# The last additions, the final norm and the store by token tile and half, inside the expert block

### What is the reference?

```python
def expert_choice_ffn(h, w_router, w_gate, w_up, w_down):
    ...
    top_val, top_idx = lax.top_k(affinity.transpose(0, 2, 1), cap)
    xe = jax.vmap(lambda hb, ib: hb[ib])(h, top_idx)
    act = jax.nn.silu(jnp.einsum('becd,edf->becf', xe, w_gate)) * jnp.einsum('becd,edf->becf', xe, w_up)
    ye = jnp.einsum('becf,efd->becd', act, w_down) * top_val[..., None].astype(h.dtype)
    return jax.vmap(lambda yb, ib: jnp.zeros((s, d), yb.dtype).at[ib.reshape(-1)].add(yb.reshape(-1, d)))(ye, top_idx)
...
        x = x + expert_choice_ffn(rms_norm_3(x, norm_ffn_g[l]), w_router[l], w_exp_gate[l], w_exp_up[l], w_exp_down[l])
    return rms_norm_3(x, norm_final_g)
```

### Which lines change?

The block of the experts takes the end of the program in. The gain is loaded at its start, into a free part of `chan`. The products on the way back go by token tile first and by half second, for every expert, and each counts by itself. The copy of half 0 of an expert's result waits for the down products of half 0 alone. After the last expert, VectorE makes four additions of 512 columns, each behind its product; ScalarE takes the squares of each half, with the root of a table loaded ahead (Sqrt in place of Ln and Exp); VectorE scales a token tile when its root is there, and SyncE stores each token tile by itself (512 KB). The blocks of the norm and of the store are gone.

```diff
--- before.py
+++ after.py
@@ -3116,7 +3116,7 @@
     return tiles + [rows_down(j) for j in range(EFF // TILE)]
 
 
-def expert_choice(k, tiles):
+def expert_choice(k, tiles, out):
 
     nc = k.nc
     tok = k.tok
@@ -3206,7 +3206,18 @@
     way_ready, way_used = k.sem("way_back_ready"), k.sem("way_back_used")
     silu, hidden, turned, act_ready = k.sem("silu"), k.sem("hidden"), k.sem("turned"), k.sem("act_ready")
     y_copied = [k.sem("y_copied0"), k.sem("y_copied1")]
-    zeroed = k.sem("zeroed")
+    zeroed, first_half = k.sem("zeroed"), k.sem("first_half_of_result")
+    stored = k.sem("stored")
+    p0, v0, a0 = k.starts()
+
+    GAIN, ADDED, STATS, NORMED = 16 * (k.count["loads"] + 1), v0, a0, v0 + 2 * TT
+    gain = k.chan[:, :, :].rearrange("p c s -> p (c s)")[:, EXP * S:EXP * S + D]
+    st = MergeStats(k)
+    out_rows = out.rearrange("b (t p) d -> t p (b d)", p=P)
+
+    def ways_added(engine, t, h):
+
+        engine.wait_ge(way_used, 2 * TT * (EXP - 1) + 2 * t + h + 1)
...
@@ -3218,12 +3229,17 @@
     with nc.Block() as block:
         @block.sync
         def _(sp):
+            sp.dma_start(gain, k.ins["norm_final_g_3"].partition_broadcast(P)).then_inc(k.loads, 16)
             with sp.Fori(0, EXP - 1) as e:
                 for q in range(RING, n_tiles + RING):
                     u, turn_of_ring = q % RING, q // RING
                     load(sp, e if q < n_tiles else e + 1, q % n_tiles, e * first + (base[u] + 1 + turn_of_ring))
             for q in range(RING, n_tiles):
                 load(sp, EXP - 1, q, (EXP - 1) * first + base[q % RING] + 1 + q // RING)
+            for t in range(TT):
+                sp.wait_ge(k.vectors, NORMED + t + 1)
+                sp.dma_start(out_rows[t], k.x[:, t, :]).then_inc(stored, 16)
+            sp.wait_ge(stored, 16 * TT)
 
         @block.gpsimd
         def _(pool):
@@ -3238,7 +3254,7 @@
             with pool.Fori(1, EXP) as e:
                 pool.wait_ge(k.tile_done[u], e * first + (base[u] + 1))
                 nc.gpsimd.tensor_copy(xe, xeT[:, :, bass.ds(e * CAP, CAP)]).then_inc(xe_ready, 1)
-                pool.wait_ge(way_used, e)
+                pool.wait_ge(way_used, e * (2 * TT))
                 nc.gpsimd.tensor_copy(way, back[:, bass.ds(e, 1), :].rearrange("p e s -> p (e s)")).then_inc(way_ready, 1)
 
         @block.tensor
@@ -3324,6 +3340,8 @@
                         for i in range(4):
                             last = nc.tensor.matmul(k.ps[32 * i:32 * i + 32, Y + h, :], act_t[:, i, j, :],
                                                     slot(q, D)[:, i, h * BANK:(h + 1) * BANK], start=j == 0, stop=j == NJ - 1)
+                        if (j, h) == (NJ - 1, 0):
+                            last.then_inc(first_half, 1)
                     last.then_inc(k.tile_done[q % RING], 1)
                     if opening:
                         spread_ways(2 * j)
@@ -3331,12 +3349,12 @@
                 if opening:
                     clear_sums()
                 pe.wait_ge(way_ready, e + 1)
-                for h in range(2):
-                    pe.wait_ge(y_copied[h], e + 2)
-                    for t in range(TT):
-                        last = nc.tensor.matmul(k.ps[:, 2 * t + h, :], way[:, t * P:(t + 1) * P], y[:, h * BANK:(h + 1) * BANK],
-                                                start=False, stop=True, skip_group_check=True)
-                last.then_inc(way_used, 1)
+                for t in range(TT):
+                    for h in range(2):
+                        if t == 0:
+                            pe.wait_ge(y_copied[h], e + 2)
+                        nc.tensor.matmul(k.ps[:, 2 * t + h, :], way[:, t * P:(t + 1) * P], y[:, h * BANK:(h + 1) * BANK],
+                                         start=False, stop=True, skip_group_check=True).then_inc(way_used, 1)
             expert(0, True)
             with pe.Fori(1, EXP) as e:
                 expert(e, False)
@@ -3361,7 +3379,7 @@
                 nc.scalar.copy(act_t.rearrange("p i j n -> p (i j n)"), k.ps[:, TURNED, :]).then_inc(act_ready, 1)
 
             def result(e):
-                tile_is_done(act, e, last_down)
+                act.wait_ge(first_half, e + 1)
                 nc.scalar.copy(y[:, 0:BANK], k.ps[:, Y, :]).then_inc(y_copied[0], 1)
             for c in (1, 3, 5):
                 gathered_tokens(c)
@@ -3375,6 +3393,14 @@
                 gate(e)
                 down(e)
                 result(e)
+            k.achain(nc.scalar.activation(st.half[:, 7:8], k.const("eps"), ACT.Sqrt))
+            for t in range(TT):
+                for h in range(2):
+                    act.wait_ge(k.vectors, ADDED + 2 * t + h + 1)
+                    k.achain(nc.scalar.activation(k.ps[:, GATE, :], k.x[:, t, h * BANK:(h + 1) * BANK], ACT.Square, accum_out=st.sums[:, 2 * t + h:2 * t + h + 1]))
+                    if h == 0:
+                        half_scalar(k, st, t)
+                root_scalar(k, st, t).then_inc(k.activations, 1)
 
         @block.vector
         def _(dve):
@@ -3412,9 +3438,16 @@
             with dve.Fori(1, EXP) as e:
                 up(e)
                 result(e)
-            dve.wait_ge(way_used, EXP)
             for t in range(TT):
-                nc.vector.tensor_tensor(k.x[:, t, :], k.x[:, t, :], k.ps[:, 2 * t:2 * t + 2, :].rearrange("p b n -> p (b n)"), ALU.add)
+                for h in range(2):
+                    ways_added(dve, t, h)
+                    cols = slice(h * BANK, (h + 1) * BANK)
+                    nc.vector.tensor_tensor(k.x[:, t, cols], k.x[:, t, cols], k.ps[:, 2 * t + h, :], ALU.add).then_inc(k.vectors, 1)
+            dve.wait_ge(k.loads, GAIN)
+            for t in range(TT):
+                dve.wait_ge(k.activations, STATS + t + 1)
+                k.vchain(nc.vector.reciprocal(st.rstd[:, t:t + 1], st.root[:, t:t + 1]))
+                nc.vector.scalar_tensor_tensor(out=k.x[:, t, :], in0=k.x[:, t, :], scalar=st.rstd[:, t:t + 1], in1=gain, op0=ALU.mult, op1=ALU.mult).then_inc(k.vectors, 1)
     for u in range(RING):
         k.tiles[u] += first * EXP
 
...
@@ -3469,48 +3502,7 @@
     group_norm_and_attentions(k, s, fill, k.xn, m.loads)
     tiles = expert_tiles(k)
     third_merge(k, m, [(u, k.tiles[u], k.slot(u, TILE).rearrange("p c n -> p (c n)"), tiles[u](0)) for u in (5, 2, 0, 3, 1, 4)])
-    expert_choice(k, tiles)
-    norm_rows(k, k.ins["norm_final_g_3"])
-
-
-def norm_rows(k, gain_row):
-
-    nc = k.nc
-    s = Scratch(k)
-    gain = s.take(D)
-    squares = s.take(TT * D).rearrange("p (t n) -> p t n", t=TT)
-    sums, rstd = k.stat[:, 0:2], k.stat[:, 2:4]
-    p0, v0, a0 = k.starts()
-    with nc.Block() as block:
-        @block.sync
-        def _(sp):
-            sp.dma_start(gain, gain_row.partition_broadcast(P)).then_inc(k.loads, 16)
-
-        @block.scalar
-        def _(act):
-            for t in range(TT):
-                last = nc.scalar.activation(squares[:, t, :], k.x[:, t, :], ACT.Square, accum_out=sums[:, t:t + 1])
-            k.achain(last)
-            k.achain(nc.scalar.activation(rstd, sums, ACT.Ln, bias=k.const("eps"), scale=1.0 / D))
-            nc.scalar.activation(rstd, rstd, ACT.Exp, scale=-0.5).then_inc(k.activations, 1)
-
-        @block.vector
-        def _(dve):
-            dve.wait_ge(k.activations, a0 + 1)
-            dve.wait_ge(k.loads, 16 * (k.count["loads"] + 1))
-            for t in range(TT):
-                nc.vector.scalar_tensor_tensor(out=k.x[:, t, :], in0=k.x[:, t, :], scalar=rstd[:, t:t + 1], in1=gain, op0=ALU.mult, op1=ALU.mult)
-    k.advance(activations=1, loads=1)
-
-
-def store(k, out):
-    nc = k.nc
-    stored = k.sem("stored")
-    with nc.Block() as block:
-        @block.sync
-        def _(sp):
-            sp.dma_start(out.rearrange("b (t p) d -> p (b t) d", p=P), k.x[:, :, :]).then_inc(stored, 16)
-            sp.wait_ge(stored, 16)
+    expert_choice(k, tiles, out)
 
 
 def program(nc, x, ins, out):
...
```

More of the change, by code:

```diff
@@ L3451, in memory_values, with third_layer @@
     return k.xs[:, 0, 2 * S:4 * S].rearrange("p (t n) -> p t n", t=TT)
-def third_layer(k, stream):
+def third_layer(k, stream, out):
     w = k.ins["w_in_3"]
@@ L3521, in program @@
         third = second_layer(k, second)
-        third_layer(k, third)
-        store(k, out)
+        third_layer(k, third, out)
 def kernel(**inputs):
```

### Where does the old version spend its time?

How to read it: one execution, slowest core, us unless ns; L and a number is a source line. 1 busy time by engine, 2 the same in 40 slices (tenths; PEclk the granted TensorE clock), 3 DMA queues, 4 the chain that set the end, 5 groups by cost and what they waited for, 6 DMA issues and landing times. The chain is left out here.

```text
span 2180.7 us, 25384 instructions
## 1 busy us (share of the span) xinstructions
PE 1739.8 (80%) x11090; PEld 1037.9 (48%) x11090; DVE 401.2 (18%) x702; ACT 292.3 (13%) x473; POOL 26.2 (1%) x42
## 2 busy tenths in 40 slices
PE   3999999999999999988899795656656665566664
PEld 1866875788588647878787441111111111111111
DVE  0224521232200012455443210000000000000001
ACT  1140303232100012230230110000000000000001
POOL 0000000000000000000100000000000000000000
PEclk9999999999999999999899798888887878877777
DMA  9242261343564323301435399999999999999996
GB/s 342 103 154 78 78 250 53 116 155 135 178 208 154 106 87 127 134 13 48 118 106 232 149 428 428 428 429 429 428 429 428 429 428 429 429 428 428 428 429 258
DMA packets 119703, 558.07 MB, mean 256 GB/s; under 512 B 15496, under 2 KB 50253, under 8 KB 94925
## 3 DMA queue, kind: packets, MB, share of 16 engines
q1 hardware_dynamic: 115493, 545.61, 62.7%
q10 hardware_dynamic: 4136, 11.36, 1.4%
HBM read 555.90 MB, written 1.05 MB: 255 GB/s over the span
## 5 line engine op out<-in xcount | busy, mean ns | idle before, releaser
L3305 PE MATMUL ps<-ring,xn 128*32 128x512 f32 x2048 | 316.1, 749 | 201.2 <-DMA ring<-in_w_exp_up 103.4
L3305 PEld LDWEIGHTS ps<-ring,xn 128*32 128x32 f32 x2048 | 61.9, 124 | 442.9 <-DMA ring<-in_w_exp_up 169.6
L3325 PE MATMUL ps<-ring,hT 128*32 128x512 f32 x1024 | 175.8, 822 | 103.2 <-DMA ring<-in_w_exp_down 95.7
L483 PE MATMUL ps<-hT,ring 128*128 128x256 f32 x1072 | 237.1, 383 | 2.0 <-PEq L2171 1.0
L483 PEld LDWEIGHTS ps<-hT,ring 128*128 128x128 f32 x1072 | 205.7, 192 | 32.3 <-issue 3.9
L1011 PE MATMUL ps<-hT,ring 128*128 128x256 f32 x768 | 179.0, 383 | 0.0
L2099 PE MATMUL ps<-hT,ring 128*128 128x256 f32 x704 | 155.1, 384 | 1.8 <-PEq L854 1.8
L1011 PEld LDWEIGHTS ps<-hT,ring 128*128 128x128 f32 x768 | 141.2, 190 | 19.8 <-issue 1.7
L2099 PEld LDWEIGHTS ps<-hT,ring 128*128 128x128 f32 x704 | 135.7, 193 | 21.0 <-issue 2.1
L3325 PEld LDWEIGHTS ps<-ring,hT 128*32 128x32 f32 x1024 | 32.5, 131 | 226.8 <-DMA ring<-in_w_exp_down 164.6
L3393 DVE TENSOR_TENSOR hT<-hT,ps 128x512 f32<-128x512 f32 x16 | 11.0, 688 | 569.9 <-PE ps L3305 564.9
(11 more groups left out here) (536 smaller groups left out, 1441.8 us busy)
## 6 DMA issues: line engine op xcount, KB each, us to landing
ring<-in_w_exp_up SPq DMA_DIRECT2D x64, 2048.0 KB, 26.1
ring<-in_w_exp_gate SPq DMA_DIRECT2D x64, 2048.0 KB, 25.6
ring<-in_w_exp_down SPq DMA_DIRECT2D x64, 2048.0 KB, 26.0
ring<-in_w_in SPq DMA_DIRECT2D x28, 2048.0 KB, 7.8
ring<-in_w_ffn_in SPq DMA_DIRECT2D x11, 2048.0 KB, 8.8
ring<-in_w_ada SPq DMA_DIRECT2D x6, 2048.0 KB, 15.6
ring<-in_w_in SPq DMA_DIRECT2D x6, 1536.0 KB, 6.7
ring<-in_w_out SPq DMA_DIRECT2D x4, 2048.0 KB, 12.5
```

The source lines that it names most:

```text
L483: last = nc.tensor.matmul(k.ps[:, 2 * slot + n // 2, (n % 2) * S:(n % 2 + 1) * S], wt[:, c, n * P:(n + 1) * P], src[:, c, 0:S], start=c == ...
L3305: last = nc.tensor.matmul(k.ps[32 * j:32 * j + 32, bank, :], xe[:, 2 * n + cc, :], slot(q, EFF)[:, cc, j * TILE:(j + 1) * TILE], start=n = ...
L3325: last = nc.tensor.matmul(k.ps[32 * i:32 * i + 32, Y + h, :], act_t[:, i, j, :], slot(q, D)[:, i, h * BANK:(h + 1) * BANK], start=j == 0, ...
```

### What were the times without the change?

| what | value |
|---|---|
| measured time, median of 3 | 2181.3 us (2181.08 to 2185.56) |
| profiled execution, its time and its span | 2182.44 us, 2180.7 us |
| TensorE busy | 1739.8 us, 80% |
| VectorE busy, ScalarE busy | 401.2 us, 292.3 us |
| granted clock of TensorE, mean | 0.903 |
| HBM read | 555.90 MB |
| weight tile of the experts, issue to landing, median | 26.0 us |
| down products of a tile, 16 records, at 2152.70 and at 2157.55 | 1.92 us, 3.47 us |
| last copies of `y`, half 0 on ScalarE, half 1 on VectorE, both from 2161.10 | 0.59 us, 0.69 us |
| squares of 1024 columns on ScalarE, the sum's read behind them | 1.06 us, 0.19 us |
| table loads of ScalarE in the last norm, from 2170.38 and 2171.99 | 1.28 us each |
| 128x1 steps of ScalarE in earlier norms (L713, L718) | 295 ns, 294 ns |
| expert stage in the 40 slices of the span | 428 to 429 GB/s from slice 24 on |

### What happened to the run time?

The kernel needs nearly the same time, 0.39% less.

| | before | after |
|---|---|---|
| measured time, median of 9 each | 2182.78 us (2181.08 to 2190.87) | 2176.63 us (2172.32 to 2179.37) |
| ratio of after to before, 95% interval | | 0.9961 (0.9952 to 0.9971) |
| span of the profiled execution | 2180.7 us | 2174.8 us |
| tail: start of the last down products to the end of the span | 23.15 us | 14.15 us |
| stream: first refill issued to the last down products | 915.16 us | 915.03 us |

The ratio says 8.5 us less on 2182.78, between 6.3 and 10.5. The medians lie 6.2 apart. The tail, which is worked out from the rows (2180.7 - 2157.55 and 2174.8 - 2160.65), became 9.0 us shorter. The span shrank by only 5.9: the profiled execution reached the expert block 3.25 us later, in code that the change doesn't touch, and the stream gave 0.13 back.

A forecast was written before the change was run, and what follows sets the result against it. The prediction took the expert stage as bound by its weight stream, so only the tail gains: 7.2 us up to the scaling plus 1.1 for the store, 8.3, less 0.4 held back, giving 2173.4 us, range 2171.6 to 2176.2.

The forecast's parts named there:

- the stream wouldn't change: Expert stage: weight tiles land at unchanged times, about every 4.9 us, and the last products still end at 2161.0.
- the gain's 512 KB fit into an empty queue: Start of the expert block: the gain goes out between 1230.1 and the first refill at 1242.4, so nothing is charged.
- a stream 1% slower: Expert stage: other release times and added increments shift the stream's rate, costing 9 us, giving 2182; slower had chance 0.02.
- The start of the way back: After the last down products: half 0 is copied during half 1's products, so it comes near 2161.05 instead of 2161.83.
- The last addition: Tail: each add of 512 columns, estimated 0.69 us, follows its product; the last ends near 2165.4 instead of 2167.9.
- the root of tile 1: ScalarE's chain in the final norm: squares of tile 1 run until 2166.95, its root is there at 2167.25.
- the end of the scaling: Final norm: the reciprocal and 1.24 us of scaling end at 2168.8 against 2176.0, a gain of 7.2 us.
- The last store: End of the kernel: it carries 512 KB, so 1.1 us come off the 4.46 from issue to the end.
- The 0.4 held back for semaphore steps: Whole change: 0.4 us kept back from the summed gain of 8.3 for semaphore steps that couldn't be read.
- the sum: Tail: the expected gain of 8.3 us, 7.2 up to the end of scaling plus 1.1 for the last store.
- the bulk: Tail up to the scaling: most of the 7.2 us gained comes from two table loads, the block's border and whole-row squares.
- A low clock in the last products: Last products: a milder miss, costing up to 3.3 us; 16 down records took 1.92 and 3.47 in this stage.

### Why was the prediction right, and where it was off?

**The outcome and its cause.** Forecast was 2173.4 us from 2181.3, 7.9 us or 0.36% less. Measured were 0.9961 of the time before, 0.39% less, 0.9952 to 0.9971. The main cause is a shorter serial end. From the start of the last down products to the end of the span (the tail) it took 23.15 us before and 14.15 after, 9.0 less, while the stream of weights ahead of it took 915.16 and 915.03. Of the 9.0, 0.79 lie ahead of the products on the way back and 8.21 behind their start (18.87 us before, 10.66 after). No single part carries it. The pieces, by kernels that did or undid one, each from the start of the way back to the end where nothing else is said:

| part | what it is worth | from |
|---|---|---|
| root's table and gain loaded ahead | 2.68 us | put alone into the kernel before: 16.19 instead of 18.87 |
| each addition behind its own product | 2.61 us | undone: 13.27 instead of 10.66 |
| two stores of 512 KB instead of one | 1.40 us | undone: 12.06 instead of 10.66 |
| the rest, 8.21 - 6.69 = 1.52 us | one scaling of 1.28 behind the last root instead of two (2.48), 1.20; the step from the last scaling to the issue of the store, 0.03 instead of 0.24, 0.21; 0.1 not placed | read from the two traces, not run by itself |
| copy of half 0 behind its own products | 0.86 us, ahead of the way back | undone: the way back started 4.43 instead of 3.49 us behind the start of the last down products, of which 0.08 is these products' own length |

The copy's part came out as 0.79, since the last down products took 3.56 us after the change and 3.47 before. The new order of the products on the way back, by token tile first, wasn't run by itself.

**What the stream does.** The prediction held that the stream wouldn't change, and that the gain's 512 KB fit into an empty queue at the start of the block. Both held: the gain landed 7.7 us before the first refill was issued, and the queue moved 428 to 429 GB/s in the windows from 1260 us to 2150 us in both traces. The way it might have ended slower, a stream 1% slower, didn't occur.

**The chain at the end.** The start of the way back was put 0.8 us earlier and came 0.79 earlier. The last addition was to end 7.85 us behind the start of the last down products (2165.4 - 2157.55) and ended 7.96 behind it; the root of tile 1 was put at 9.70 and came at 9.59; the end of the scaling at 11.25, and it came at 11.11.

**The step that was too small: the store.** The last store, of 512 KB, was credited with 1.1 us against the 4.46 from issue to end of the whole store. It took 3.0, 1.46 less, and with one store put back the end came 1.40 later. The 0.4 held back for semaphore steps wasn't needed either. So the tail gained 9.0 where the sum gave 8.3 and the forecast 7.9. Of the 0.7 beyond the sum, 0.36 are the store, 0.21 the step from the last scaling to its issue (0.24 before, 0.03 after), which the sum left as it was, and 0.14 a scaling that ended sooner. By the Trainium skill, page "DMA: Bandwidth & Descriptors", section "Anatomy of one DMA — SWDGE (gpsimd) path", a transfer costs a fixed part of about 2.0 us plus its bytes at 436 GB/s, a fit made for transfers that GpSimd issues; that would be an estimate of 3.2 us for 512 KB and 4.4 for 1024 KB. Here, issued by SyncE, 2.6 and 4.0 were measured from issue to landing, so halving the transfer saved 1.4 where that fit gives 1.2, and from the two an estimate of the fixed part here is 1.2 us (2.6 - 1.4).

**The step that named the wrong bulk.** The prediction said that of the 7.2 us up to the scaling, two table loads, the block's border and whole-row squares were the bulk, and charged nothing for the gain's transfer. It cost nothing indeed, but its early load also has a worth that was missed. With the root's table ahead alone, the stretch from the products on the way back to the end became 1.76 us shorter, and VectorE waited for the gain 0.9 us beyond the root; only with the gain loaded early as well did it become 2.68 shorter. And the additions behind their own products, which start ScalarE's unbroken chain 2.6 us earlier, are worth as much as both loads; the sum had them, as a last addition that ends at 2165.4 instead of 2167.9, but not among the bulk. Whole-row squares had no large part. The timeline of the kernel before:

```profile
2168.17 1.06 ACT L3492 ACTIVATE ring<-x 128x1024 f32<-128x1024 f32 x1 [6.49 <-PEq L3218]
...
2170.17 0.19 ACT L3492 ACTIVATION_READ_ACCUMULATOR ring<-x 128x1 f32 x1
2170.38 1.28 ACT L3494 ACT_TABLE_LOAD   x1
2171.67 0.29 ACT L3494 ACTIVATE stat<-stat,constants 128x2 f32<-128x2 f32 x1
2171.99 1.28 ACT L3495 ACT_TABLE_LOAD   x1
2173.28 0.20 ACT L3495 ACTIVATE stat<-stat 128x2 f32<-128x2 f32 x1
```

The squares of both tiles took 2.19 us in one go (2168.17 to 2170.36), and in halves, with their scalar steps, 4.15 (2166.09 to 2170.24). Halves cost ScalarE more and win by starting early. The block's border between the additions and the squares was 0.28 (2167.89 to 2168.17).

**On the table loads.** They took 1.28 us each in every trace. The Trainium skill, page "ScalarE: Activation LUTs", section "What ACT_TABLE_LOAD costs", has 1283 ns for the load, and the traces agree with it. It adds a drain of some 1380 ns to each switch to a different set. The measurement decides here: in the last norm before, ScalarE had 0.01 to 0.03 us between a load and its neighbours (squares to 2170.36, load 2170.38 to 2171.66, function at 2171.67), and no drain of that length stands in this end.

**The absolute time.** The median of nine after, 2176.63, lies 0.4 above the range's top of 2176.2, though the ratio times 2181.3 gives 2172.8, well inside. What the prediction left out is the scatter ahead of the expert block: the first work of the expert block came at 1230.1 before, 1231.6 and 1231.8 in two kernels built on it, 1233.4 after, and 1230.4 to 1233.7 in four runs of kernels built on that. The kernel before was itself measured at 2182.78 in nine executions, 1.5 above the 2181.3 of the first three. The range was drawn for the change's terms alone, from one set of three.

**The clock.** A low clock in the last products was named as a miss of up to 3.3 us, a figure whose terms weren't given. The last down products met it before and after alike (3.47 and 3.56 us for 16 records, against 1.92 at the higher level), so it cancels there. The products on the way back ran at 1.00 in both (3.67 and 3.74), and that was in part luck: in the profiled execution after the change the granted clock was 0.50 up to 2164.0 and 1.00 behind it, and they started at 2164.14. With only the copy of half 0 put behind all down products, the clock was 0.50 from 2154 to about 2167 in both profiled executions, the products took 6.11 and 6.12 us, and the end came 2.1 us later by that.

### What carries over to other kernels?

Where the stage ahead of the end is bound by a stream, price the end by its own serial chain from the last product, and measure it from there, or from a later event where the clock differs in that product, since the whole time scattered more (2172.3 to 2179.4 here) than most parts of the change are worth. Ask of each load that is taken off a chain what was hidden behind it: here the gain's transfer took back 0.9 us of what the table loads gave until it was moved too. In a chain that starts with the first piece of data, an earlier first piece is worth its whole lead, even when the pieces make the engine work longer.

### What was not expected of the hardware?

The upstream code, the same in both kernels, differed by 3.25 us between the two profiled executions. It agreed to 0.1 us at 292.5, where a table load of ScalarE started in both; at 365.1 and 366.7 the next one stood 1.6 apart, at 413.1 and 415.6 2.4 apart, and at 880.6 and 883.9 3.3 apart. For the first of these steps the traces show what goes with it. The window from 290 to 300 us in the kernel before, after the change, and with each addition behind all four products, with the granted clock third from the end:

```profile
290.00:300.00 10.00, 7.25 (x27) 4.82 (x26) 2.35 (x9) 2.67 (x4) 0.00 (x0) 0.83 0.84 298
290.00:300.00 10.00, 7.25 (x21) 4.40 (x20) 2.35 (x9) 2.67 (x4) 0.00 (x0) 0.67 0.82 298
290.00:300.00 10.00, 7.25 (x34) 5.49 (x33) 2.35 (x9) 2.67 (x4) 0.00 (x0) 1.00 0.85 300
```

From the one table load to the next it took 72.6 us in the three of the eight profiled executions where this clock was 0.83, 74.3 in the two where it was 0.66 and 0.67, and 71.2 in the three where it was 1.00. So 3 us of the scatter between executions go with the level of the clock in one stretch of 10 us, in code that is the same in all. What sets the level there, and what the later steps come from, is open.

The products on the way back took 3.67 to 3.74 us in six profiled executions and 6.11 to 6.12 in two. In all eight they follow down products that had waited for a weight tile. The granted clock in them is 1.00 in the six, and in the two 0.50 until about 2167. What sets which of the two is open.
